# y transposed by DMA transposes on SyncE's queue instead of by TensorE and a copy on VectorE, in a two-layer hybrid decoder on eight cores

## The chip, the cores and the metric

The kernel runs on 8 cores of one Trainium2 chip. Each core computes one of the eight sequences of the batch and shares nothing with the others. The metric is the device time of the slowest core in microseconds, so less is better.

## What is computed

Every core takes x (2048 tokens by 1024 channels) through two layers, and a final RMS norm. A layer has a mixer and a gated feed-forward part. The mixer, cut to what matters here:

```
h = rms_norm(x) * (1 + scale1) + shift1
proj = h @ w_in
y_pool = causal multi-scale pooling of proj's first 256 columns   # 256 columns
y_ret  = silu(r_g) * head_rms(chunkwise_retention(rq, rk, rv))    # 384 columns
y_gla  = silu(g_g) * head_rms(chunked_gla(gq, gk, gv, log_alpha)) # 384 columns
mixed  = concat([y_pool, y_ret, y_gla]) @ w_out
x      = x + gate1 * mixed
```

The last two parts of y, 768 columns together, are what the change is about.

## The kernel before

The tokens of a core are taken in 16 chunks of 128, two chunks making a duo of 256. In the mixer the five engines each run a hand-written program with one call for each t from -2 (or 0) to 17: `pe_iter` on TensorE, `dve_iter` on VectorE, `act_iter` on ScalarE, `pool_iter` on GpSimd. Iteration t attends to chunk t (scores, output, norm and gate), projects chunk t+1, and does a quarter-by-quarter output projection of an earlier duo. Engines meet only through semaphores, and each engine runs its own instructions strictly in the order in which they are written.

The values o of chunk t leave TensorE with the 128 tokens on the partitions. VectorE divides them by their head norm (L1431) and multiplies them by the gates into `ybuf`, 128 tokens by 768 channels in bf16 (L1438, semaphore `v_y`). The output projection contracts over channels, so it needs y with channels on the partitions. Before the change TensorE transposes the six 128x128 blocks of `ybuf` into a PSUM bank (L895, `p_yt`), and VectorE copies them at the end of its iteration into `yT` (L1454, `v_yt`). `yT` has two halves of 256 tokens, one for each duo; the two channel blocks of the pooling part are put there by ScalarE (`a_pm`).

The output projection is `pe_wo` (L744): eight 16-matmul pieces for one duo, spread over two iterations. Of the duo of chunks t-2 and t-1, for even t, iterations t and t+1 do two pieces each. The piece `pe_wo(e, l, t, 0)` stands early in an iteration, right behind the scores (L770) and one small matmul (L778), and it is the first reader of both chunks' y. An even iteration therefore needs what VectorE made in the iteration just before it, while an odd one needs only what the iteration before already used. The order on TensorE from the point where the y of chunk t exists to that piece is: transposes of q and k (L722), projection for the retention gate (L735), the transposes of y (L895), two pooling matmuls (L899), projection for the other gate (L735), and then iteration t+1 with scores (L770), L778 and `pe_wo`.

SyncE has no arithmetic here and issues DMAs only, in one program: the first modulation weights, x (`sp_x`, 1 MB each), five blocks of `w_out` through two staging buffers (L436, each waiting for ScalarE to have scaled an earlier one, `a_wo`), in layer 0 the last four parts of x, between the layers 48 loads of `ada_t` (L414), and at the end the output. The second staging buffer of `w_out` lies in the second half of `yT`. GpSimd issues the other loads, among them three 256 KB loads of `ada_w` for most iterations of layer 0. In the last three iterations of a layer's mixer the statistics of the second norm (L730) and its application on VectorE (L1381) come in, and TensorE begins the feed-forward part's first matmuls (L926).

Of the kernel before, what the change touches and what calls it, by code (L numbers as in the profile page):

```python
# [139 lines left out]
def build(nc):  # L140
# [190 lines left out]
    d_wd = [Tally(nc, "d_wd_%d" % i) for i in range(3)]  # L331
    d_wda = Tally(nc, "d_wda")
    d_wdx = [Tally(nc, "d_wdx_%d" % i) for i in range(5)]
    d_crow = Tally(nc, "d_crow"); d_adar = [Tally(nc, "d_adar_%d" % i) for i in range(3)]
    d_out = [Tally(nc, "d_out_%d" % i) for i in range(2)]
    d_outb = Tally(nc, "d_outb")

    def sems(text):
        return [Tally(nc, n) for n in text.split()]

    (p_mod, p_st, p_ga, p_sc, p_gl, p_wo, p_cs, p_ds, p_o, p_qkr, p_v, p_u, p_qkg, p_pool, p_tr, p_gr, p_pm, p_gg, p_yt,
     p_n2st, p_up, p_dn, p_ost) = sems(
        "p_mod p_st p_ga p_sc p_gl p_wo p_cs p_ds p_o p_qkr p_v p_u p_qkg p_pool p_tr p_gr p_pm p_gg p_yt "
        "p_n2st p_up p_dn p_ost")

    (a_crow, a_am, a_c, a_hi, a_trig, a_sq, a_ln, a_rstd, a_ga, a_e1, a_sph, a_spb, a_eb, a_sqo, a_v, a_ls, a_rs, a_u, a_pool, a_sgr, a_pm, a_sgg, a_wo,
# [1 line left out]
        "a_crow a_am a_c a_hi a_trig a_sq a_ln a_rstd a_ga a_e1 a_sph a_spb a_eb a_sqo a_v a_ls a_rs a_u a_pool a_sgr a_pm a_sgg a_wo "  # L348
        "a_n2sq a_n2ln a_n2rs a_y a_silu a_osq a_oln a_ors")

    (v_cst, v_cp, v_lo, v_trig, v_ch, v_mod, v_der, v_zero, v_gc, v_mk, v_x, v_tmp, v_rb, v_rot, v_ss, v_qkg, v_y1, v_y, v_tr, v_h, v_yt,
     v_n2, v_hal, v_conv, v_dn, v_ob) = sems(
        "v_cst v_cp v_lo v_trig v_ch v_mod v_der v_zero v_gc v_mk v_x v_tmp v_rb v_rot v_ss v_qkg v_y1 v_y v_tr v_h v_yt "
        "v_n2 v_hal v_conv v_dn v_ob")

    g_h2, g_am, g_zero, g_F, g_sp, g_ps, g_sqs, g_n1, g_R, g_rbf, g_kp, g_n2, g_act, g_last = sems("g_h2 g_am g_zero g_F g_sp g_ps g_sqs g_n1 g_R g_rbf g_kp g_n2 g_act g_last")
# [31 lines left out]


    T6 = ps[6].bitcast(BF16).rearrange("p (q t) -> p q t", q=8)  # L390
    Y7 = ps[7][:, 0:384].bitcast(BF16).rearrange("p (i t) -> p i t", i=6)
    O01 = ps01[:, :].rearrange("p (b c) -> p b c", b=2)[:, :, 0:384]
    S01 = ps01[:, :].rearrange("p (b c) -> p b c", b=2)[:, :, 384:512]
    V23 = ps23[:, :].rearrange("p (b c) -> p b c", b=2)[:, :, 0:384]
# [8 lines left out]
    def sp_x(e, i):  # L403
        d_xin[i].up(e.dma_start(out=X[:, i].rearrange("p k t -> p (k t)"), in_=xT[i]), 16)


    def sp_adar(e):
# [3 lines left out]
        for i in range(48):  # L411
            if i >= 3:
                e.wait_ge(a_am.sem, i - 2)
            d_adar[i % 3].up(e.dma_start(out=adar[i % 3], in_=ada_t[i]), 16)  # L414

    def sp_program():
        e = nc.sync
        d_cols.up(e.dma_start(out=cols, in_=cols_d), 16)
        d_tab.up(e.dma_start(out=posi, in_=pos_d), 16)
        d_tab.up(e.dma_start(out=ctab, in_=ctab_d), 16)  # L420
        for jc in range(16):
            if jc >= 8:
                e.wait_ge(v_lo.sem, jc - 7)
            d_mod32[jc % 8].up(e.dma_start(out=modring32[jc % 8], in_=ada_w[0, jc]), 16)
        e.wait_ge(d_winr[KC - 2].sem, 16)
        for l in range(2):
            if l == 1:
                sp_adar(e)
                e.wait_ge(p_dn.sem, 32); e.wait_ge(v_dn.sem, 32)
            if l == 0:  # L430
                e.wait_ge(p_mod.sem, 16)
            for i, k in enumerate(WSC):
                if l == 0 and i in (2, 4):
                    sp_x(e, i // 2 + 1)
                e.wait_ge(a_wo.sem, nn(5 * l + i - 1))
                d_wst[i % 2].up(e.dma_start(out=wst[i % 2], in_=w_out[l][k * 128:(k + 1) * 128, :]), 16)  # L436
            if l == 0:
                for i in range(4, 8):
                    e.wait_ge(v_h.sem, i - 2)
                    sp_x(e, i)  # L440
        for i in range(8):
            e.wait_ge(v_ob.sem, i + 1)
            d_out[i % 2].up(e.dma_start(out=outT[i, :, 0:8 * FBW[i]], in_=ob[:, i % 2, 0:8 * FBW[i]]), 16)
        e.wait_ge(v_ob.sem, 9)
        d_out[0].up(e.dma_start(out=outT[7, :, 1024:1536], in_=ob[:, 0, 0:512]), 16)
        e.wait_ge(d_out[0].sem, 16 * 5)
        e.wait_ge(d_out[1].sem, 16 * 4)
# [309 lines left out]
    def pe_iter(e, l, t):  # L757
# [26 lines left out]
        if in_w(t):  # L784
            du = (t - 2) // 2
            if t == 2:
                e.wait_ge(d_wout.sem, 48 * (l + 1)); e.wait_ge(a_wo.sem, 5 * (l + 1))
            e.wait_ge(v_yt.sem, 16 * l + 2 * du + 2); e.wait_ge(a_pm.sem, 16 * l + 2 * du + 2)
            e.wait_ge(v_qkg.sem, 16 * l + min(t, 15) + 1)
            e.wait_ge(a_pm.sem, 16 * l + min(t, 16))  # L790
            if not in_c(t):
                e.wait_ge(v_x.sem, n_x(l, t - 1, 0))
            pe_wo(e, l, t, 0)

        if len(mods(l, t)):
            e.wait_ge(v_mod.sem, 2)
            e.wait_ge(v_yt.sem, nn(g))
            for i in mods(l, t):
                e.wait_ge(d_mod[i % 3].sem, 16 * (i // 3 + 1))
                pe_mod(e, MODPS(i), modring[i % 3], cact)  # L800

        if in_t(t):
            e.wait_ge(v_yt.sem, nn(g))
            e.wait_ge(a_v.sem, g + 1); e.wait_ge(g_kp.sem, g + 1)
            for q in range(4):
                for h in range(2):
                    ins = e.matmul(ps[7][:, 96 * q:96 * q + 96], kpad[:, 2 * q + h, :], v[:, 96 * (2 * q + h):96 * (2 * q + h) + 96],
                                   start=(h == 0), stop=(h == 1))
# [81 lines left out]
            pe_ga(e, ga_duo(t), ps[5])  # L890

        if in_t(t):
            e.wait_ge(v_y.sem, g + 1); e.wait_ge(a_pool.sem, g + 1)
            for i in range(6):
                ins = e.transpose(Y7[:, i, :], ybuf[:, 128 * i:128 * i + 128], ident)  # L895
            p_yt.up(ins)
            e.wait_ge(a_pm.sem, g); e.wait_ge(v_x.sem, n_x(l, t, 0))
            for a in range(2):
                ins = e.matmul(ps[4][:, 256 + 128 * a:384 + 128 * a], PWblk[:, a, :], pooledT[:, a, :], start=True, stop=True)  # L899
            p_pm.up(ins)  # L900
            if t == 15:
                e.wait_ge(v_y1.sem, 16 * (l + 1))
                pe_up_first(e, l, 1)
# [488 lines left out]
    def dve_iter(e, l, t):  # L1392
# [41 lines left out]
            e.wait_ge(p_qkg.sem, n + 1); e.wait_ge(a_eb.sem, n + 1)  # L1434
            v_qkg.up(e.tensor_tensor(qkt[:, 8:16, 0:48], ps[4][:, 0:384].rearrange("p (c d) -> p c d", c=8), ebn.rearrange("p (c d) -> p c d", c=8), ALU.mult))  # L1435
        if in_t(t):
            e.wait_ge(v_y1.sem, g + 1); e.wait_ge(a_sgr.sem, g + 1); e.wait_ge(a_sgg.sem, g + 1); e.wait_ge(p_yt.sem, g)
            v_y.up(e.tensor_tensor(ybuf, sqO, sg[:, t % 2], ALU.mult))  # L1438
        if in_w(t):
            dve_wo(e, l, t, 1)  # L1440
        if in_c(t):
# [3 lines left out]
            for h in range(2):  # L1445
                ins = e.tensor_copy(qz[64 * h:64 * h + 64, :, h, :].rearrange("p (a q) t -> p a q t", a=2), T6v[64 * h:64 * h + 64, :, 0])
            v_tr.up(ins)
        if in_t(t):
            e.wait_ge(p_yt.sem, g + 1)
            if t == 2:  # L1450
                e.wait_ge(a_wo.sem, 5 * l + 4)
            if t >= 4:
                e.wait_ge(p_wo.sem, n_wo(l, 2 * (t // 2) - 1, 1))
            v_yt.up(e.tensor_copy(yT[:, t // 2 % 2, 2:8, 128 * (t % 2):128 * (t % 2) + 128], Y7))  # L1454

    def dve_ffn(e, l):

# [79 lines left out]
```

## Time and profile before

| what | value |
|---|---|
| median of 3 runs | 1598.4 us (1597.32 to 1650.32) |
| the profiled execution's own time | 1598.23 us |
| its span, slowest core (4) | 1597.0 us |
| spans of the 8 cores | 1583.8 to 1597.0 us |
| TensorE busy | 1470.5 us, 92% |
| VectorE busy | 991.5 us, 62% |
| mixer of layer 0 | about 90 to 360 us |
| mixer of layer 1 | about 850 to 1120 us |

The span is the time from the first to the last instruction on the core; what lies around it is 1.2 us. TensorE's busy time counts a matmul from its start to its modelled end, so neighbouring matmuls overlap; the step from one group's start to the next one's start is what a group costs. Positions in the trace are microseconds from the span's start.

### The profile page before, as it was taken

What the parts mean: (1) busy time and instruction counts of PE and PEld (TensorE: products, weight loads), DVE (VectorE), ACT (ScalarE), POOL (GpSimd) and SP (SyncE); (2) the same over time, 40 slices, a digit from 0 to 9 for tenths busy, and PEclk for the clock granted to TensorE, in tenths of its full rate; (3) what the DMA queues carried; (4) which work ended last, traced back from release to release, by engine and by line L of the source; (5) the groups of instructions that cost most, each with busy time, mean ns of one, the idle gap of its engine ahead of it and who ended that gap; (6) DMA issues with size and microseconds to landing.
All of it is one profiled execution on the core that took longest, in us unless ns stands there. A gap on an engine that the chain in (4) does not pass through costs nothing.

```text
span 1597.0 us, 29592 instructions; the slowest of 8 cores (1583.8 to 1597.0 us)
## 1 busy us (share of the span) xinstructions
PE 1470.5 (92%) x10154; PEld 849.7 (53%) x10239; DVE 991.5 (62%) x1368; ACT 822.8 (52%) x1419; POOL 811.7 (51%) x714
## 2 busy tenths in 40 slices
PE   0479999989999999999897999998999999999998
PEld 0357777764444444444345677776444444444457
DVE  6556776777777327776125677677777632777545
ACT  3365566655666317776116566664554420666432
POOL 3456665565776446776544555556334450334301
PEclk9989999999999999999999999999999999999999
DMA  9973441028767448774781000002644542644362
GB/s 278 187 177 68 77 78 15 2 45 166 155 150 153 81 107 151 150 154 94 134 159 44 2 2 1 2 2 41 103 76 73 79 88 44 109 76 74 48 170 107
DMA packets 40273, 148.60 MB, mean 93 GB/s; under 512 B 5568, under 2 KB 5824, under 8 KB 38208
## 3 DMA queue, kind: packets, MB, share of 16 engines
q0 software_dynamic: 26304, 90.31, 35.2%
q1 hardware_dynamic: 13392, 54.03, 10.5%
q10 hardware_dynamic: 432, 2.36, 0.4%
q8 instruction: 87, 1.43, 0.4%
q14 instruction: 58, 0.48, 0.1%
HBM read 228.58 MB, written 8.39 MB: 148 GB/s over the span
## 4 chain that ended last, share of the span: by engine, by line
PE 73%; DMA 8%; DVE 8%; issue 4%; ACT 4%; POOL 2%; DVEq 0%; ACTq 0%; SPq 0%; POOLq 0%
PE ps L945 35%; PE ps L735 12%; PE ps L965 11%; PE ps L744 5%; PE ps L1024 3%; DMA arena<-w_up 2%; DMA arena<-w_in 2%; DMA arena<-ada_w 2%; DVE arena L1406 1%; PE ps L722 1%; DMA arena<-w_down 1%; DVE arena L1428 1%; PE ps L730 1%; DVE arena L1424 1%; DMA arena<-ada_t 1%
## 5 line engine op out<-in xcount | busy, mean ns | idle before, releaser
L945 PE MATMUL ps<-arena 128*128 128x512 bf16 x2728 | 598.8, 380 | 7.0 <-DMA arena<-w_up 2.7
L945 PEld LDWEIGHTS ps<-arena 128*128 128x128 bf16 x2784 | 272.0, 98 | 333.0 <-issue 5.4
L614 POOL TENSOR_TENSOR arena<-arena 128x1024 bf16<-128x1024 f32 x88 | 207.2, 2354 | 275.2 <-ACT arena L1249 275.2
L1490 DVE SCALAR_TENSOR_TENSOR arena<-ps,arena 128x1023 f32<-128x1023 f32 x176 | 225.7, 1283 | 149.7 <-ACT arena L1241 149.6
L735 PE MATMUL ps<-arena 128*128 128x384 bf16 (+1 forms) x1736 | 297.6, 325 | 1.4 <-ACT arena L1125 1.1
L1491 DVE SCALAR_TENSOR_TENSOR arena<-ps,arena 128x1022 f32<-128x1022 f32 x176 | 225.5, 1281 | 18.4
L735 PEld LDWEIGHTS ps<-arena 128*128 128x128 bf16 x1736 | 166.2, 99 | 89.8 <-issue 8.0
L1241 ACT ACTIVATE arena<-ps,arena 128x1022 f32<-128x1022 f32 (+1 forms) x176 | 212.1, 1205 | 0.2 <-issue 0.2
L965 PE MATMUL ps<-arena 128*128 128x512 bf16 x904 | 201.6, 381 | 6.5 <-DMA arena<-w_down 4.9
L1510 DVE SCALAR_TENSOR_TENSOR arena<-ps,arena 128x512 f32<-128x512 f32 (+2 forms) x80 | 50.7, 642 | 219.2 <-PE ps L965 157.0
L965 PEld LDWEIGHTS ps<-arena 128*128 128x128 bf16 x924 | 90.5, 98 | 114.2 <-issue 8.3
L744 PE MATMUL ps<-arena 128*128 128x256 bf16 x1024 | 123.7, 276 | 9.7 <-ACT arena L1180 6.5
L1240 ACT ACTIVATE arena<-ps,arena 128x1 f32<-128x1 f32 x176 | 52.3, 347 | 145.6 <-PE ps L945 145.6
L600 POOL TENSOR_TENSOR arena<-arena 128x1024 f32<-128x1024 f32 x48 | 112.9, 2360 | 12.9 <-DMA arena<-ada_t 10.3
L744 PEld LDWEIGHTS ps<-arena 128*128 128x128 bf16 x1024 | 100.3, 99 | 26.0 <-issue 10.7
L1249 ACT ACTIVATE arena<-arena 128x1024 f32<-128x1024 f32 x88 | 93.0, 1056 | 13.9 <-DVE arena L1491 13.9
L530 POOL TENSOR_TENSOR arena<-arena 128x2048 f32<-128x2048 f32 x16 | 73.7, 4605 | 24.0 <-DVE arena L1381 15.0
L577 POOL COPY arena<-arena 128x192 bf16<-128x192 bf16 x64 | 34.1, 560 | 99.9 <-DVE arena L1435 99.9
L1237 ACT COPY arena<-ps 128x2 f32<-128x2 f32 x88 | 14.2, 162 | 133.9 <-PE ps L945 133.9
L1390 DVE SCALAR_TENSOR_TENSOR arena<-ps,arena 128x256 f32<-128x256 f32 x128 | 55.4, 476 | 34.8 <-PE ps L744 34.8
L1245 ACT ACTIVATE arena<-arena 128x1024 f32<-128x1024 f32 x48 | 50.7, 1057 | 45.3 <-POOL arena L600 45.3
L1024 PE MATMUL ps<-arena 128*128 128x128 bf16 (+2 forms) x657 | 70.3, 268 | 2.8 <-DMA arena<-w_down 2.5
(189 smaller groups left out, 1895.7 us busy)
## 6 DMA issues: line engine op xcount, KB each, us to landing
arena<-w_up POOLq DMA_DIRECT2D x88, 512.0 KB, 6.5
arena<-ada_t SPq DMA_DIRECT2D x48, 512.0 KB, 4.1
arena<-w_down POOLq DMA_DIRECT2D x32, 704.0 KB, 9.4
arena<-w_in POOLq DMA_DIRECT2D x16, 644.0 KB, 19.2
arena<-ada_w SPq DMA_DIRECT2D x16, 512.0 KB, 15.6
arena<-ada_w POOLq DMA_DIRECT2D x32, 256.0 KB, 6.7
outT<-arena SPq DMA_DIRECT2D x7, 1024.0 KB, 3.9
arena<-xT SPq DMA_DIRECT2D x6, 1024.0 KB, 7.1
```

The costliest lines, as they stand in the source:

```text
L530: g_n2.up(e.tensor_tensor(dst, X[:, du], rstd.unsqueeze(1).broadcast_to([128, KC, 256]), ALU.mult))
L600: g_am.up(e.tensor_tensor(adar[i % 3], adar[i % 3], crow, ALU.mult))
L614: g_act.up(e.tensor_tensor(actb[:, j, :], Y[:, j % 2, 0, :], Y[:, j % 2, 1, :], ALU.mult))
L735: ins = e.matmul(ps[bank][:, 0:c1 - c0], hT[:, c // 2 % 2, k, 128 * (c % 2):128 * (c % 2) + 128], Win[:, k, c0:c1], start=(k == 0), stop=( ...
L744: ins = e.matmul(ps[4 + b][:, 256 * i:256 * i + 256], Wout[:, k, (m0 + i) * 128:(m0 + i + 1) * 128], yT[:, (t - 2) // 2 % 2, k, :], start= ...
L945: ins = e.matmul(pair(u)[:, 512 * tb:512 * tb + 512], wu[:, J % 3, k, 128 * q:128 * q + 128], src[:, k, :], start=(k == 0), stop=(k == KC ...
L965: ins = e.matmul(ps[6 + tb], w[:, j, :], actb[:, j, 512 * tb:512 * tb + 512], start=(j == 0), stop=(j == NJ - 1))
L1024: ins = e.matmul(b[:, 0:w_], w[:, j, :], actb[:, j, c0:c0 + w_], start=(j == 0), stop=(j == NJ - 1))
L1241: a_y.up(e.activation(Y[:, j % 2, q, 2 * hf:1024], pair(u)[:, 2 * hf:1024], AF.Identity, bias=col(("cb", l), ch, 1), scale=c2))
L1249: a_silu.up(e.activation(Y[:, J % 2, 1, :], Y[:, J % 2, 1, :], AF.Silu))
L1490: chain(e, e.scalar_tensor_tensor(Yb[:, 1:1024], P[:, 0:1023], col(("cw", l), 44 + ch, 1), Yb[:, 1:1024], ALU.mult, ALU.add))
L1491: v_conv.up(e.scalar_tensor_tensor(Yb[:, 2:1024], P[:, 0:1022], col(("cw", l), ch, 1), Yb[:, 2:1024], ALU.mult, ALU.add))
```

## The change

The six transposes on TensorE and the copy on VectorE are gone, and with them the semaphores `p_yt` and `v_yt` and the view `Y7` of PSUM bank 7. In their place SyncE waits for `v_y` of the chunk (and for the half of `yT` to be free) and issues six DMA transposes, each of one 128x128 bf16 block, from `ybuf` straight to its place in `yT`. They count on a new semaphore `d_yt`, 16 for each, 96 for each chunk. `pe_wo` waits for `d_yt` of both chunks of its duo. VectorE waits for `d_yt` of the chunk before ahead of writing `ybuf` again. Where TensorE waited for `v_yt` or `v_y` to reuse bank 7, it now waits for `a_pool`, ScalarE's read of that bank. In layer 0 the loads of the last four parts of x move in between: part t/2+4 behind the transposes of chunks 0, 2, 4 and 6.

```diff
+    def sp_yt(e, l, t):
+        e.wait_ge(v_y.sem, 16 * l + t + 1)
+        if t == 2:
+            e.wait_ge(a_wo.sem, 5 * l + 4)
+        if t >= 4:
+            e.wait_ge(p_wo.sem, n_wo(l, 2 * (t // 2) - 1, 1))
+        for i in range(6):
+            d_yt.up(e.dma_start_transpose(out=yT[:, t // 2 % 2, 2 + i, 128 * (t % 2):128 * (t % 2) + 128], in_=ybuf[:, 128 * i:128 * i + 128]), 16)
...
-            if l == 0:
-                for i in range(4, 8):
-                    e.wait_ge(v_h.sem, i - 2)
-                    sp_x(e, i)
+            for t in range(16):
+                sp_yt(e, l, t)
+                if l == 0 and t in (0, 2, 4, 6):
+                    e.wait_ge(v_h.sem, t // 2 + 2)
+                    sp_x(e, t // 2 + 4)
...
-            e.wait_ge(v_yt.sem, 16 * l + 2 * du + 2); e.wait_ge(a_pm.sem, 16 * l + 2 * du + 2)
+            e.wait_ge(d_yt.sem, 96 * (16 * l + 2 * du + 2)); e.wait_ge(a_pm.sem, 16 * l + 2 * du + 2)
...
-            e.wait_ge(v_yt.sem, nn(g))
+            e.wait_ge(a_pool.sem, nn(g))
...
-            e.wait_ge(v_y.sem, g + 1); e.wait_ge(a_pool.sem, g + 1)
-            for i in range(6):
-                ins = e.transpose(Y7[:, i, :], ybuf[:, 128 * i:128 * i + 128], ident)
-            p_yt.up(ins)
+            e.wait_ge(a_pool.sem, g + 1)
...
-            e.wait_ge(v_y1.sem, g + 1); e.wait_ge(a_sgr.sem, g + 1); e.wait_ge(a_sgg.sem, g + 1); e.wait_ge(p_yt.sem, g)
+            e.wait_ge(v_y1.sem, g + 1); e.wait_ge(a_sgr.sem, g + 1); e.wait_ge(a_sgg.sem, g + 1); e.wait_ge(d_yt.sem, 96 * g)
             v_y.up(e.tensor_tensor(ybuf, sqO, sg[:, t % 2], ALU.mult))
...
-        if in_t(t):
-            e.wait_ge(p_yt.sem, g + 1)
-            if t == 2:
-                e.wait_ge(a_wo.sem, 5 * l + 4)
-            if t >= 4:
-                e.wait_ge(p_wo.sem, n_wo(l, 2 * (t // 2) - 1, 1))
-            v_yt.up(e.tensor_copy(yT[:, t // 2 % 2, 2:8, 128 * (t % 2):128 * (t % 2) + 128], Y7))
```

## Rows read from the trace of the kernel before

**Rows 1.** Busy time by stretches: us, each engine's busy time, TensorE's clock, DMA share, GB/s.

```profile
130.00:260.00 130.00, 129.74 (x1424) 99.00 (x1423) 92.06 (x175) 79.65 (x168) 84.68 (x103) 1.00 0.44 73
915.00:1090.00 175.00, 170.00 (x1674) 127.83 (x1672) 127.01 (x233) 108.37 (x228) 101.79 (x111) 1.00 0.01 2
```

**Rows 2.** TensorE in order of time, odd iteration 11 of layer 0 into 12: start, us.

```profile
283.59 0.61 PE L722 MATMUL ps<-arena 128*128 128x128 bf16 x8
284.03 1.46 PE L735 MATMUL ps<-arena 128*128 128x384 bf16 x8
285.33 0.50 PE L895 MATMUL ps<-arena 128*128 128x128 bf16 x6
285.67 0.28 PE L899 MATMUL ps<-arena 128*128 128x128 bf16 x2
285.78 1.46 PE L735 MATMUL ps<-arena 128*128 128x384 bf16 x8
287.60 1.91 PE L744 MATMUL ps<-arena 128*128 128x256 bf16 x16
289.34 0.51 PE L807 MATMUL ps<-arena 128*128 128x96 bf16 x8
...
290.36 2.76 PE L735 MATMUL ps<-arena 128*128 128x384 bf16 x16
```

**Rows 3.** VectorE in the same stretch, and its write of ybuf for chunk 10.

```profile
267.49 0.95 DVE L1438 TENSOR_TENSOR arena<-arena 128x768 bf16<-128x768 f32 x1
...
283.09 0.95 DVE L1438 TENSOR_TENSOR arena<-arena 128x768 bf16<-128x768 f32 x1
286.00 0.56 DVE L1454 COPY arena<-ps 128x768 bf16<-128x768 bf16 x1
287.79 1.23 DVE L1398 TENSOR_TENSOR arena<-ps,arena 128x1024 bf16<-128x1024 f32 x1 [1.22 <-PE ps L770]
```

**Rows 4.** DMA issues: KB each, median us to landing.

```profile
arena<-pos SPq DMA_DIRECT2D x1, 8.0 KB, 2.5
arena<-pool_w POOLq DMA_DIRECT2D x8, 8.0 KB, 3.8
arena<-ada_w POOLq DMA_DIRECT2D x32, 256.0 KB, 6.7
```

**Rows 5.** SyncE's queue in order of time: start and length of the issuing.

```profile
1.49 0.42 SPq L419 DMA_DIRECT2D arena<-pos  x1
105.51 0.33 SPq L436 DMA_DIRECT2D arena<-w_out  x1
105.92 0.38 SPq L404 DMA_DIRECT2D arena<-xT  x1
831.11 36.63 SPq L436 DMA_DIRECT2D arena<-w_out  x5
```

**Rows 6.** VectorE's writes of ybuf for chunk 1 of both layers.

```profile
116.15 0.95 DVE L1438 TENSOR_TENSOR arena<-arena 128x768 bf16<-128x768 f32 x1
877.14 0.95 DVE L1438 TENSOR_TENSOR arena<-arena 128x768 bf16<-128x768 f32 x1
```

**Rows 7.** TensorE at iteration 2 of both layers, and at iteration 3 of layer 1.

```profile
123.77 3.02 PE L744 MATMUL ps<-arena 128*128 128x256 bf16 x16 [3.22 <-ACT arena L1180]
...
884.82 2.89 PE L744 MATMUL ps<-arena 128*128 128x256 bf16 x16 [3.27 <-ACT arena L1180]
887.50 0.85 PE L807 MATMUL ps<-arena 128*128 128x96 bf16 x8
...
889.22 2.76 PE L735 MATMUL ps<-arena 128*128 128x384 bf16 x16
...
902.21 1.91 PE L744 MATMUL ps<-arena 128*128 128x256 bf16 x16
903.96 0.50 PE L807 MATMUL ps<-arena 128*128 128x96 bf16 x8
```

**Rows 8.** TensorE's granted clock behind that wait, and in iteration 3.

```profile
884.80:889.00 4.20, 4.18 (x35) 0.59 0.00 0
904.00:908.00 4.00, 4.00 (x50) 1.00 0.02 4
```

**Rows 9.** TensorE at the end of layer 0's mixer.

```profile
352.30 3.66 PE L744 MATMUL ps<-arena 128*128 128x256 bf16 x32
357.55 3.65 PE L744 MATMUL ps<-arena 128*128 128x256 bf16 x32 [1.60 <-DVE arena L1390]
```

**Rows 10.** VectorE in the same stretch.

```profile
348.87 0.96 DVE L1438 TENSOR_TENSOR arena<-arena 128x768 bf16<-128x768 f32 x1 [0.31 <-DVE arena L1431]
356.54 1.65 DVE L1390 SCALAR_TENSOR_TENSOR arena<-ps,arena 128x256 f32<-128x256 f32 x4
```

More of the change, by code:

```diff
@@ L333, in build @@
     d_wdx = [Tally(nc, "d_wdx_%d" % i) for i in range(5)]
-    d_crow = Tally(nc, "d_crow"); d_adar = [Tally(nc, "d_adar_%d" % i) for i in range(3)]
+    d_yt = Tally(nc, "d_yt"); d_crow = Tally(nc, "d_crow"); d_adar = [Tally(nc, "d_adar_%d" % i) for i in range(3)]
     d_out = [Tally(nc, "d_out_%d" % i) for i in range(2)]
@@ L339, in sems @@
         return [Tally(nc, n) for n in text.split()]
-    (p_mod, p_st, p_ga, p_sc, p_gl, p_wo, p_cs, p_ds, p_o, p_qkr, p_v, p_u, p_qkg, p_pool, p_tr, p_gr, p_pm, p_gg, p_yt,
+    (p_mod, p_st, p_ga, p_sc, p_gl, p_wo, p_cs, p_ds, p_o, p_qkr, p_v, p_u, p_qkg, p_pool, p_tr, p_gr, p_pm, p_gg,
      p_n2st, p_up, p_dn, p_ost) = sems(
-        "p_mod p_st p_ga p_sc p_gl p_wo p_cs p_ds p_o p_qkr p_v p_u p_qkg p_pool p_tr p_gr p_pm p_gg p_yt "
+        "p_mod p_st p_ga p_sc p_gl p_wo p_cs p_ds p_o p_qkr p_v p_u p_qkg p_pool p_tr p_gr p_pm p_gg "
         "p_n2st p_up p_dn p_ost")
@@ L349, in build @@
         "a_n2sq a_n2ln a_n2rs a_y a_silu a_osq a_oln a_ors")
-    (v_cst, v_cp, v_lo, v_trig, v_ch, v_mod, v_der, v_zero, v_gc, v_mk, v_x, v_tmp, v_rb, v_rot, v_ss, v_qkg, v_y1, v_y, v_tr, v_h, v_yt,
+    (v_cst, v_cp, v_lo, v_trig, v_ch, v_mod, v_der, v_zero, v_gc, v_mk, v_x, v_tmp, v_rb, v_rot, v_ss, v_qkg, v_y1, v_y, v_tr, v_h,
      v_n2, v_hal, v_conv, v_dn, v_ob) = sems(
-        "v_cst v_cp v_lo v_trig v_ch v_mod v_der v_zero v_gc v_mk v_x v_tmp v_rb v_rot v_ss v_qkg v_y1 v_y v_tr v_h v_yt "
+        "v_cst v_cp v_lo v_trig v_ch v_mod v_der v_zero v_gc v_mk v_x v_tmp v_rb v_rot v_ss v_qkg v_y1 v_y v_tr v_h "
         "v_n2 v_hal v_conv v_dn v_ob")
@@ L390, in build @@
     T6 = ps[6].bitcast(BF16).rearrange("p (q t) -> p q t", q=8)
-    Y7 = ps[7][:, 0:384].bitcast(BF16).rearrange("p (i t) -> p i t", i=6)
     O01 = ps01[:, :].rearrange("p (b c) -> p b c", b=2)[:, :, 0:384]
@@ L802, in pe_iter @@
         if in_t(t):
-            e.wait_ge(v_yt.sem, nn(g))
+            e.wait_ge(a_pool.sem, nn(g))
             e.wait_ge(a_v.sem, g + 1); e.wait_ge(g_kp.sem, g + 1)
```

## The prediction

> **What bounds the kernel now.** I began with the page's busy shares and its chain that ended last, which both point to TensorE, then took the busy time by stretches for the two mixers, since the change touches nothing else. In the steady part of layer 0's mixer TensorE is busy 129.74 of 130 us, and in layer 1's 170.0 of 175, while no other engine passes 127 [rows 1]. So in the mixers the time is TensorE's instruction stream, and anything that takes instructions out of it, or makes it stand still, moves the end one for one. The second view is the order of time on TensorE and on VectorE around the place of the change [rows 2, 3]. The reader should look there at two things: how long the transposes take in the stream, and how much time lies between the end of VectorE's write of ybuf and the first output matmul that needs it.
>
> **What is removed.** From the start of the six transposes to the start of the next group pass 0.34 us (285.33 to 285.67) [rows 2]. There are 16 chunks in each of 2 layers, so 32 x 0.34 = 10.9 us leave the bounding engine. The copy on VectorE, 0.56 us, is hidden: right behind it VectorE waits 1.22 us for the scores [rows 3], so its 32 x 0.56 us are worth nothing while TensorE is the bound. The reused-bank waits move from v_yt to ScalarE's earlier read of the same bank; that read ends before y_pool's matmuls, so this costs nothing. All that can be gained is 10.9 us, 0.7%.
>
> **What is added: a DMA round trip into a gap of 3.2 us.** The y of chunk 11 is written at 283.09 + 0.95 = 284.04, and the first pe_wo of iteration 12 starts at 287.60, 3.56 us later [rows 2, 3]. Without the transposes that start comes 0.34 earlier, so the slack is 3.22 us. It is so in every even iteration; an odd iteration's pe_wo needs nothing new. Call D the time from the end of VectorE's write to the landing of the sixth DMA transpose. Whenever D is over 3.2 us, TensorE stands at the wait of pe_wo, and queued behind it are all matmuls of the iteration; VectorE then waits for pe_wo's result, and GpSimd and ScalarE for both, so nothing makes it good.
>
> **How long D is.** No row of the trace shows a transpose by DMA, nor a copy from SBUF to SBUF. The nearest small transfer on this queue is the load of the positions, 8 KB, 2.5 us to landing [rows 4]; another small one, from GpSimd's queue, has a median of 3.8 [rows 4]. Issuing takes SyncE 0.33 to 0.42 us for a plain transfer [rows 5]. With six in a row, D = 2.5 + 5 g, where g is the distance at which they finish. The lower end of g is the plain issue, 0.42: D = 4.6 us. The upper end is that each transpose only begins when the one before has landed, 2.5: D = 15.0 us. Neither row is nearer to the case than the other: the bytes (32 KB each) are few, but the pieces are small, with 128 rows of 256 B, and each block has to be cut and turned. I take the geometric middle of 0.42 and 2.5, g = 1.02, hence D = 7.6 us.
>
> The Trainium skill, "Advanced Engine Details and Errata", section "X-Bar Transpose (TRN2)", says that such transposes run as fast as regular DMAs; by that rule the lower end would hold, and it is the first rival below. Against it, the page "DMA: Bandwidth & Descriptors", on the fast descriptor generation, gives 631 sequencer cycles for a small transpose on earlier generations, and for a transpose within SBUF one push for every tile, 32 cycles each for a large one. No row here shows either.
>
> **The sum at D = 7.6.**
> - Even iterations 4 to 14, six in a layer, twelve in all: 7.6 - 3.2 = 4.4 us each, 52.8 us.
> - Iteration 2: here TensorE already waits 3.22 and 3.27 us for ScalarE's scaling of w_out. The wait ends at 123.77, 6.67 us behind the end of the write at 117.10; in layer 1 it is 884.82 against 878.09 [rows 6, 7]. With all shifted by 0.3 there is cover of about 6.3 us, so 1.3 us each, 2.6 in both.
> - Iteration 16, the first one without projections: y of chunk 15 is ready at 348.87 + 0.95 = 349.8 [rows 10]. pe_wo's first half takes 1.75, but VectorE applies its result only from 356.54 on, because the second norm keeps it [rows 10]. So the wait costs 349.8 + D + 1.75 - 356.54 = D - 5.0 = 2.6 us a layer, 5.2 in both, although TensorE idles longer.
> - The clock. Behind the waits of 3.22 and 3.27 us the same 16 matmuls of pe_wo take 3.02 and 2.89 instead of 1.91 us [rows 7], and the granted clock of 884.8 to 889 is 0.59, down to its lower level of 1.2 GHz for most of that stretch, against 1.00 later [rows 8]. From the start of that pe_wo to that of the projection behind it pass 889.22 - 884.82 = 4.40 us. Of these pe_wo to L807 takes 2.68 against 1.75 in iteration 3, and L807 to the projection 1.72 [rows 7] against 1.02 in iteration 12 [rows 2]. That is 0.93 + 0.70, or 1.6 us for a dip. Twelve new waits, of 4.4 us each, are longer than these two, so I charge 12 x 1.6 = 19 us. Waits of 1.60 us leave no mark: the 32 matmuls behind one take 3.65 us, as the 32 before it took 3.66 [rows 9].
> - Removed: 10.9 us.
>
> 52.8 + 2.6 + 5.2 + 19 - 10.9 = +69 us. The profiled execution took 1598.2 us, the median is 1598.4, so the two stand for one another, and the forecast is 1668 us, 4.3% slower.
>
> **Edits that I cost at nothing.** VectorE's next write of ybuf waits for d_yt of the chunk before. From the end of chunk 10's write to the start of chunk 11's pass 283.09 - 268.44 = 14.65 us [rows 3], so D has to be over that for this to bite. The cover is thinner at the start: SyncE gets to chunk 0's transposes only behind the last w_out load, at 105.9 in layer 0 and 831.11 + 36.63 = 867.7 in layer 1 [rows 5], and chunk 1 is written at 116.15 and 877.14 [rows 6], so from D = 9.4 or 10.2 us on these add the excess. The loads of x behind chunks 0, 2, 4 and 6 are waited for by a v_h of the same iteration, which comes earlier than that iteration's v_y, and SyncE holds nothing else for 15 us; their megabyte lies between two sets of transposes. Behind the mixer SyncE starts ada_t only after chunk 15's six, but that queue waits for the second norm on VectorE anyway, later than v_y of chunk 15. What I can't exclude is that GpSimd's loads in layer 0, when the DMA engines are busy 0.44 of the time [rows 1], stretch D there: 256 KB of them need 6.7 us [rows 4]. Two microseconds on four to six even iterations would be +8 to +12 us; I leave it out of the sum and in the range.
>
> **The rivals.**
> - Short queue: the six finish at the rate of plain issues, D = 4.6 us. Then 12 x 1.4 = 17 us of waits, no dip of the clock, nothing at iterations 2 and 16, less 10.9: +6 us, 1604 us. For it: few bytes, an idle queue, and in layer 1 DMA engines with nothing to do (share 0.01) [rows 1]. Against it: six small transfers with a turn in each, and a landing row that is for a load without one. This case reaches to D of about 6.5, where the change costs 2%.
> - Not slower: D is under 3.2 + 10.9 / 12 = 4.1 us, so the waits cost less than the removed instructions. At full cover, D of 3.2 or less, 1587 us. Its mechanism is that all of the round trip lies under the 3.2 us of gate projection and scores, and it decides in favour from a landing in 4.1 us. Against it stands that even one small load takes 2.5 us [rows 4], which leaves 0.3 us for each of the other five, less than one plain issue.
> - One at a time: g = 2.5, D = 15.0. Waits 12 x 11.8 = 142, iteration 2 gives 2 x 8.7 = 17, iteration 16 gives 2 x 10 = 20, the clock 19, the late start of chunk 0 some 10, less 10.9: +197, 1795 us. It would follow if the transposes share one path that takes one block at a time.
> - Bound by pieces: if a block's transposition breaks into many small writes, D passes 14.6 us and VectorE's own wait for ybuf limits every iteration, not only the even ones. From there each further microsecond of D costs 32, so that 18 us give 1595 + 197 + 100, about 1890 us.
> - That the change does not do what it says would show as TensorE or VectorE still doing the work; the diff leaves no such instruction, so it gets no chance of its own.
>
> **Chances.** Forecast case, D between 6.5 and 11 us, 1632 to 1730 us: 0.40. Short queue, 1597 to 1632: 0.22. Not slower than before: 0.04. One at a time, 1730 to 1810: 0.26. Bound by pieces: 0.08. The range from 1600 to 1820 leaves out the not slower case, the edge of the short one, and the last. What a measurement of this kernel can tell from no change is about 2%, 32 us. Faster by more than that can't come from 10.9 us: 0.01. Within 2% are the short queue and the not slower case: 0.26, of which I take 0.25 for the edge. Slower: 0.74.
>
> **What would show it.** In the profile after, pe_wo's line (L744's successor) should have idle time before it, released by a DMA from arena to arena, some 4.4 us at each even iteration from 4 to 14, and none at odd ones. The groups of the transposes and of the copy should be gone. The granted clock should dip behind these waits. The DMA issues should show 192 transposes on SyncE's queue, with about 1 us from one to the next. The prediction is wrong in size if the distance g is not 1 us: each 0.1 us of it is worth about 6 to 8 us of time. It is wrong in kind if VectorE waits for the DMAs ahead of its write of ybuf, or if other loads' landing times grow because of the small pieces.

## The result and the profile after

The changed kernel takes 1712.05 us (median of 4 runs, 1709.2 to 1712.43). Against the kernel before the ratio is 1.0711, with a 95% interval of 1.0685 to 1.0737, so it is 7.1% slower. Its profiled execution has a span of 1711.2 us on core 4, where the one before had 1597.0: 114 us more, where the forecast had 69. For the runs named e6, e7 and e9 to e12 the granted clock of one die was lower than the other's in some or all of the executions, so what is told of them is the time of the slowest core of die 0 (cores 0 to 3) where that die was the undisturbed one, beside that of the kernel before on the same chip: 1594.1 us for e6 and e7, and 1636.3 us for e9 to e12, where die 0 too was granted only 0.96 of the full clock and not 0.99.

The first view is TensorE in order of time, from iteration 9 of layer 0 into iteration 10. It lies at the same time as the stretch that [rows 2] show of before, but that one is iteration 11 into 12: by then the changed kernel is two iterations behind. Both go from an odd iteration into an even one.

```profile
284.68 1.46 PE L744 MATMUL ps<-arena 128*128 128x384 bf16 x8
285.98 0.28 PE L905 MATMUL ps<-arena 128*128 128x128 bf16 x2
286.09 1.46 PE L744 MATMUL ps<-arena 128*128 128x384 bf16 x8
287.39 0.60 PE L779 MATMUL ps<-arena 128*128 128x256 bf16 x4
287.83 0.25 PE L787 MATMUL ps<-arena 128*128 128x192 bf16 x1
293.88 3.57 PE L753 MATMUL ps<-arena 128*128 128x256 bf16 x16 [5.80 <-DMA arena<-arena]
297.24 0.61 PE L671 MATMUL ps<-arena 128*128 128x1 bf16 x16
```

The group of the transposes is gone between L744 and L905. Then TensorE stands for 5.80 us in front of pe_wo (now L753), released by a DMA from arena to arena. Behind the wait the 16 matmuls take 3.57 us instead of 1.91. The second view is VectorE and SyncE's queue in the same stretch, one fence each.

```profile
283.75 0.95 DVE L1444 TENSOR_TENSOR arena<-arena 128x768 bf16<-128x768 f32 x1
...
297.56 0.88 DVE L1396 SCALAR_TENSOR_TENSOR arena<-ps,arena 128x256 f32<-128x256 f32 x2 [8.23 <-PE ps L753]
```

```profile
284.82 7.47 SPq L422 DMA_TRANSPOSE arena<-arena  x6
```

VectorE ends its write of ybuf at 284.70, the six transposes hold SyncE's queue from 284.82 for 7.47 us, and pe_wo starts at 293.88. So D, from the end of the write to the start that it releases, is 9.18 us. What a single one takes is in the view of the line L422: the time on the queue (ns, least, median, most) and from issue to landing.

```profile
L422 SPq DMA_TRANSPOSE arena<-arena x192: 1094/1232/2737, 107.3 to 1221.1; - x192
...
  PE ps L753: 112.8, 16
  DVE arena L1444: 16.4, 3
...
DMA to landing us min/median/max: 2.2/2.4/12.7
```

A transpose holds the queue 1.23 us; the landing of 2.4 us counts from its issue. 5 x 1.23 + 2.4 and the 0.1 us to the first issue are 8.7 us. This is D as the prediction defines it, up to the landing: the sixth is issued at 291.1 and lands at about 293.5. What fills the last 0.4 us until pe_wo starts no view shows. In all, TensorE waits 112.8 us for these DMAs, in 16 waits, one for each even iteration of 2 to 16 in two layers. Odd iterations have none. The clock behind such a wait, and behind the same iteration's second step of pe_wo, in front of which there is no wait (stretch, busy times, granted clock, DMA share, GB/s), to set beside [rows 8]:

```profile
293.90:298.00 4.10, 4.10 (x37) 3.10 (x38) 0.44 (x2) 0.00 (x0) 0.00 (x0) 0.50 0.00 0
306.20:310.00 3.80, 3.80 (x41) 2.92 (x39) 3.65 (x7) 3.67 (x5) 2.04 (x3) 1.00 0.02 4
```

The third view is the end of layer 0's mixer, which in the kernel before is [rows 9, 10]. First TensorE, then VectorE, then GpSimd.

```profile
401.15 1.89 PE L932 MATMUL ps<-arena 128*128 128x512 bf16 x8
416.85 8.39 PE L753 MATMUL ps<-arena 128*128 128x256 bf16 x50 [13.81 <-DMA arena<-arena]
```

```profile
399.26 0.96 DVE L1437 TENSOR_TENSOR arena<-ps,arena 128x768 f32<-128x768 f32 x1 [1.20 <-ACT arena L1142]
406.53 0.96 DVE L1444 TENSOR_TENSOR arena<-arena 128x768 bf16<-128x768 f32 x1 [6.31 <-DMA arena<-arena]
...
420.53 0.88 DVE L1396 SCALAR_TENSOR_TENSOR arena<-ps,arena 128x256 f32<-128x256 f32 x2 [9.68 <-PE ps L753]
```

```profile
391.85 1.68 POOL L499 DMA_DIRECT2D arena<-w_up  x3 [2.92 <-PE ps L744]
```

GpSimd starts three 512 KB loads of w_up at 391.85. The last three transposes of chunk 14 are issued behind them, and then the six of chunk 15:

```profile
L422 SPq DMA_TRANSPOSE arena<-arena x3: 1233/1244/2552, 392.2 to 396.1; - x3
...
DMA to landing us min/median/max: 10.3/11.4/12.7
```

```profile
L422 SPq DMA_TRANSPOSE arena<-arena x6: 1094/1232/1233, 407.6 to 413.8; - x6
...
DMA to landing us min/median/max: 2.2/2.4/2.4
```

So it is chunk 14's transposes that land late, 10.3 to 12.7 us after their issue, while chunk 15's are as fast as anywhere. VectorE waits 6.31 us before it may write chunk 15's y into ybuf, the usual D follows, and TensorE waits 13.81 us for both; in layer 1 the same waits are 4.3 and 12.65 us.

The same happens once more, at the start of layer 0. SyncE issues chunk 0's six transposes from 107.30 to 114.3, GpSimd issues three 256 KB loads of ada_w at 112.33, and the last transpose takes 8.2 us to land. Here are VectorE's write of chunk 1 and, behind it, TensorE's scores of iteration 2:

```profile
122.58 1.13 DVE L1444 TENSOR_TENSOR arena<-arena 128x768 bf16<-128x768 f32 x1 [5.78 <-DMA arena<-arena]
```

```profile
125.17 0.64 PE L779 MATMUL ps<-arena 128*128 128x256 bf16 x4 [4.91 <-DVE arena L1452]
132.87 3.34 PE L753 MATMUL ps<-arena 128*128 128x256 bf16 x16 [6.90 <-DMA arena<-arena]
```

These three are all of VectorE's waits for the transposes, 16.4 us. In the steady part there is none.

### The profile page after: what moved, and what is told of

The parts are those of the page before. It is cut to its first block, busy times and chain, and to the rows that moved or that the text cites. A ratio compares the mean times of both kernels' runs of the same rounds, so it can differ in the third digit from the quotient of the medians.

```text
span 1711.2 us, 29421 instructions; the slowest of 8 cores (1690.5 to 1711.2 us)
## 1 busy us (share of the span) xinstructions
PE 1491.8 (87%) x10047; PEld 852.9 (50%) x10047; DVE 957.2 (56%) x1336; ACT 823.0 (48%) x1419; POOL 808.4 (47%) x714
## 4 chain that ended last, share of the span: by engine, by line
PE 69%; DMA 9%; SPq 7%; DVE 5%; issue 4%; ACT 4%; POOL 2%; DVEq 0%; ACTq 0%; POOLq 0%
PE ps L951 35%; PE ps L971 10%; PE ps L744 9%; SPq L422 7%; PE ps L753 6%; DMA arena<-arena 4%; PE ps L1030 3%; DMA arena<-w_in 2%; DMA arena<-ada_w 1%; DVE arena L1444 1%; DMA arena<-w_down 1%; DVE arena L1434 1%; PE ps L816 1%; DMA arena<-ada_t 1%; ACT arena L1134 1%
## 5 line engine op out<-in xcount | busy, mean ns | idle before, releaser
L951 PEld LDWEIGHTS ps<-arena 128*128 128x128 bf16 x2784 | 272.1, 98 | 330.2 <-issue 2.6
L744 PE MATMUL ps<-arena 128*128 128x384 bf16 (+1 forms) x1736 | 296.1, 324 | 1.3 <-ACT arena L1131 1.1
L753 PE MATMUL ps<-arena 128*128 128x256 bf16 x1024 | 148.1, 309 | 112.8 <-DMA arena<-arena 112.8
L1490 DVE SCALAR_TENSOR_TENSOR arena<-ps,arena 128x1022 f32<-128x1022 f32 x176 | 225.5, 1281 | 19.4 <-DVE arena L1489 1.4
L744 PEld LDWEIGHTS ps<-arena 128*128 128x128 bf16 x1736 | 165.6, 99 | 89.4 <-issue 8.7
L753 PEld LDWEIGHTS ps<-arena 128*128 128x128 bf16 x1024 | 111.3, 110 | 143.4 <-issue 117.0
L971 PEld LDWEIGHTS ps<-arena 128*128 128x128 bf16 x924 | 90.6, 98 | 112.7 <-issue 7.0
L609 POOL TENSOR_TENSOR arena<-arena 128x1024 f32<-128x1024 f32 x48 | 113.1, 2363 | 11.1 <-DMA arena<-ada_t 8.5
L1129 ACT ACTIVATE arena<-ps,arena 128x192 f32<-128x192 f32 x32 | 13.5, 421 | 209.3 <-PE ps L763 178.6
L1255 ACT ACTIVATE arena<-arena 128x1024 f32<-128x1024 f32 x88 | 93.0, 1056 | 13.9 <-DVE arena L1490 13.9
L572 POOL TENSOR_TENSOR arena<-arena 128x384 f32<-128x384 f32 x32 | 26.7, 835 | 124.5 <-DVE arena L1423 124.4
```

The source lines that it names most:

```text
L609: g_am.up(e.tensor_tensor(adar[i % 3], adar[i % 3], crow, ALU.mult))
L744: ins = e.matmul(ps[bank][:, 0:c1 - c0], hT[:, c // 2 % 2, k, 128 * (c % 2):128 * (c % 2) + 128], Win[:, k, c0:c1], start=(k == 0), stop=( ...
L753: ins = e.matmul(ps[4 + b][:, 256 * i:256 * i + 256], Wout[:, k, (m0 + i) * 128:(m0 + i + 1) * 128], yT[:, (t - 2) // 2 % 2, k, :], start= ...
L951: ins = e.matmul(pair(u)[:, 512 * tb:512 * tb + 512], wu[:, J % 3, k, 128 * q:128 * q + 128], src[:, k, :], start=(k == 0), stop=(k == KC ...
L971: ins = e.matmul(ps[6 + tb], w[:, j, :], actb[:, j, 512 * tb:512 * tb + 512], start=(j == 0), stop=(j == NJ - 1))
L1255: a_silu.up(e.activation(Y[:, J % 2, 1, :], Y[:, J % 2, 1, :], AF.Silu))
```

## Experiments

The theory is that the time goes into waits of pe_wo at even iterations, that their length is set by the number of DMA instructions, each of which holds SyncE's queue 1.23 us, and that at a layer's end the w_up loads make them longer. The expectations call the number of instructions as the cause theory A, and the transposing itself theory B. The rivals are that the transposing itself takes that time, by block or by bytes; that the round trip within SBUF does; and that the transposes disturb other work.

**e1, one instruction for six blocks.**

```diff
-        for i in range(6):
-            d_yt.up(e.dma_start_transpose(out=yT[:, t // 2 % 2, 2 + i, 128 * (t % 2):128 * (t % 2) + 128], in_=ybuf[:, 128 * i:128 * i + 128]), 16)
+        d_yt.up(e.dma_start_transpose(out=yT[:, t // 2 % 2, 2:8, 128 * (t % 2):128 * (t % 2) + 128], in_=ybuf), 16)
```

with 16 in place of 96 for each chunk in the waits.

> One DMA transpose of 128x768 a chunk in place of six of 128x128, same bytes, same places. Theory A (the wait is made by the number of instructions: each holds SyncE's queue 1.23 us): one issue of about 1.3 us and 2.4 us to landing, so D about 3.7 us, waits of pe_wo of about 0.5 us, no dip of the clock, 1592 to 1602 us. Theory B (the transposing itself takes 1.2 us a block, on the queue or in the data path): the one instruction holds the queue about 7.4 us, D stays at 9.2 us, waits at 5.8 us, 1705 to 1715 us. Between them, if an instruction costs a fixed part and a part for each 16-row tile, D and the time are between.

Measured: 1591.1 us, a ratio to before of 0.9954 (0.9939 to 0.9970). All of the loss is gone, and the kernel is a little faster than the one before. The line of the transpose on SyncE's queue, and then that queue, VectorE and TensorE from iteration 11 into 12:

```profile
L421 SPq DMA_TRANSPOSE arena<-arena x32: 1211/1212/1981, 109.6 to 1099.4; - x32
...
  PE ps L752: 7.5, 3
...
DMA to landing us min/median/max: 2.7/2.8/5.3
```

```profile
285.55 1.21 SPq L421 DMA_TRANSPOSE arena<-arena  x1
```

```profile
284.46 0.95 DVE L1443 TENSOR_TENSOR arena<-arena 128x768 bf16<-128x768 f32 x1
```

```profile
288.55 0.25 PE L786 MATMUL ps<-arena 128*128 128x192 bf16 x1
288.75 1.91 PE L752 MATMUL ps<-arena 128*128 128x256 bf16 x16
```

Six times the data hold the queue as long as one block did, 1.21 us, and land in 2.8 us instead of 2.4. The write of ybuf ends at 285.4, so the landing at about 288.4 comes before pe_wo's start at 288.75, and no wait is shown in front of it. Theory B, the transposing as the cost, falls.

**e2, plain copies in place of transposes.** The edit replaces `dma_start_transpose` by `dma_start` in the loop of six; y is left untransposed.

> The six DMAs of a chunk are plain copies from SBUF to SBUF instead of transposes, so y reaches the output projection untransposed; everything else as in the changed kernel. Theory A and B alike (a transpose is dearer than a plain DMA): issues of 0.35 to 0.45 us, D 4.6 us, waits of 1.4 us, 1600 to 1610 us. Rival (the round trip itself, not the transpose, is dear within SBUF): issues or landing much longer than 0.42 and 2.5 us, and the time stays over 1650 us.

Measured: 1629.0 us, ratio 1.0221 (1.0160 to 1.0283), between the 1600 to 1610 us of the theory and the 1650 us of the rival.

```profile
L422 SPq DMA_DIRECT2D arena<-arena x192: 464/601/1772, 105.5 to 1136.7; - x192
...
  PE ps L753: 36.0, 14
...
DMA to landing us min/median/max: 1.7/1.9/5.6
```

A plain copy within SBUF holds the queue 0.60 us, not the 0.33 to 0.42 of the loads in [rows 5]; so 5 x 0.60 + 1.9 = 4.9 us, and waits of 36 us in all. Six instructions are dear even without a transpose, and a transpose costs double a copy on the queue. The theory's figure for a plain issue was too low, and with it its time. The 36 us less the removed 10.9 are 25 of the 31 us. Another part is the clock: of the twelve waits of iterations 4 to 14, which last 1.7 to 3.2 us, seven have the following 16 matmuls at 2.7 to 3.6 us instead of 1.91, as here in layer 1:

```profile
963.42 3.27 PE L753 MATMUL ps<-arena 128*128 128x256 bf16 x16 [2.30 <-DMA arena<-arena]
```

**e3, only the even chunks 2 to 12 by DMA.** In e3, e4, e9 and e10 a condition on the chunk chooses between both ways; the one for e3 is `t % 2 == 0 and 2 <= t < 14`.

```diff
             for t in range(16):
-                sp_yt(e, l, t)
+                if by_dma(l, t):
+                    sp_yt(e, l, t)
...
             e.wait_ge(a_pool.sem, g + 1)
+            if not by_dma(l, t):
+                e.wait_ge(v_y.sem, g + 1)
+                for i in range(6):
+                    ins = e.transpose(Y7[:, i, :], ybuf[:, 128 * i:128 * i + 128], ident)
+                p_yt.up(ins)
```

> Only the even chunks 2 to 12 of each layer go by six DMA transposes, all others by TensorE and VectorE's copy as before. Theory (the whole cost is the wait of an even iteration for the chunk just before it): no wait of pe_wo for a DMA, clock 0.99, 12 sets of transposes leave TensorE at 0.34 us each, -4 us, 1592 to 1598 us. Rival (the transposes disturb others: loads, SBUF access, GpSimd's loads): a share of the loss stays, 12 of 32 sets of 113 us would be up to +40 us, with longer durations or landing times somewhere.

Measured: ratio 0.9998 (0.9984 to 1.0013). No wait of pe_wo for a DMA is left, though the 72 transposes hold the queue 1.23 us each as before. Six instructions for a chunk bring no wait where the next iteration doesn't want it. The expected 4 us less are not seen, though: the interval ends at 2.6 us less. So the disturbance of other work, the rival, is at most some 6 us (from 4 less to the interval's other end, 2 us more), not the 40 that it could have been.

**e9, only the odd chunks by DMA**, the condition `t % 2 == 1`.

> Only the odd chunks of each layer go by six DMA transposes, the even ones by TensorE and VectorE's copy as before: the counterpart of e3_even_by_dma. Theory (only an odd chunk's y is wanted by the very next iteration): pe_wo waits 5.8 us at each even iteration as in the changed kernel, about 100 us in all; less the end of a layer, where chunk 14 no longer stands ahead of chunk 15 (some 5 us a layer), 1690 to 1710 us. Rival (the cost goes with the number of sets, or SyncE's queue falls behind by running from one chunk into the next): half of 113 us, 1645 to 1665 us.

Measured on die 0: 1745.6 us, where before has 1636.3: +109 us, of an expected 92 to 112, with 16 waits of pe_wo.

```profile
  PE ps L762: 99.8, 16
...
DMA to landing us min/median/max: 2.2/2.3/4.4
```

Half of the sets of transposes carry nearly the whole of the loss (114 us in the changed kernel). With e3 this settles which sets cost. And with chunk 14 on TensorE no transpose lands later than 4.4 us, chunk 15's among them: the late ones of the changed kernel are chunk 14's.

**e4, chunks 14 and 15 by TensorE again**, the condition `t < 14`.

> Chunks 14 and 15 of each layer go by TensorE and VectorE's copy as before, the other 28 by DMA. Theory (at a layer's end the transposes stand beside GpSimd's loads of w_up, land 10 to 13 us late and hold VectorE and then pe_wo): the waits of 13.8 and 12.7 us at iteration 16 and of 6.3 and 4.3 us before ybuf are gone, of some 14 and 11 us about 20 come back after the wait for w_up has returned, 1688 to 1695 us. Rival (these waits lie beside VectorE's second norm anyway): less than 8 us come back, over 1704 us.

Measured: 1694.7 us, ratio 1.0596 (1.0573 to 1.0618), 17.4 us less than the changed kernel, and 85.7 us of waits in 14. **e10, only chunks 14 and 15 by DMA**, `t >= 14`, is its counterpart.

> Only chunks 14 and 15 of each layer go by six DMA transposes: the counterpart of e4_end_by_pe. Theory (at a layer's end they stand beside the loads of w_up): two waits of 12 to 14 us at iteration 16, of which about 3 us a layer are covered by VectorE's second norm, 1612 to 1622 us. Rival (the end costs no more than the forecast's 2.6 us a layer, and e4_end_by_pe's gain was something else): 1600 to 1606 us.

Measured on die 0: 1658.9 against 1636.3 us, +22.6 us, at the upper end of the 14 to 24 us that were expected.

```profile
L430 SPq DMA_TRANSPOSE arena<-arena x24: 1094/1232/2477, 338.7 to 1162.4; - x24
...
  PE ps L762: 26.3, 2
  DVE arena L1458: 9.6, 2
...
DMA to landing us min/median/max: 2.2/2.3/11.1
```

The four last sets of 32 are worth 17 to 23 us, some 5 us each. In layer 0 of e10 the w_up loads start at 341.70; the four transposes of chunk 14 issued from 341.2 to 346.3 land after 6.5 to 11.1 us, and chunk 15's six, issued from 357.0 on, after 2.2 to 2.3. That the loads are the cause is read from this order in time alone; they were not moved away in any run.

**e5, no transposes for chunks 4 to 15.** Chunks 0 to 3 go by TensorE, `sp_yt` issues nothing for the others, and pe_wo waits for `v_y` alone.

> Chunks 0 to 3 of each layer go by TensorE as before; chunks 4 to 15 are not transposed at all (their y is left out, pe_wo reads what is in yT and waits only for v_y). This is what the removal alone is worth. Prediction's term: 24 x 0.34 = 8 us less, about 1590 us. Rival (part of the removed time is only turned into another wait, on VectorE's chain of an even iteration or in the w_up loads behind the mixer): less than 4 us less, 1594 us or more.

Measured: ratio 0.9993 (0.9984 to 1.0002), at most 2.6 us less, not 8, which is the rival's case. In the profile the stretch from pe_wo of iteration 2 to that of iteration 16 is 224.9 us in layer 0 (125.4 to 350.3) where before has 228.5 (123.77 to 352.30), and 221.0 in layer 1 (882.4 to 1103.4) where before has 225.5 (884.82 to 1110.30): 8.1 us less, the 24 x 0.34 of the prediction. Behind iteration 16 some of it is lost again:

```profile
350.26 3.66 PE L760 MATMUL ps<-arena 128*128 128x256 bf16 x32
356.70 3.48 PE L760 MATMUL ps<-arena 128*128 128x256 bf16 x17 [2.78 <-DVE arena L1408]
```

TensorE gets there 2.0 us earlier than in [rows 9] and waits 1.2 us longer, 2.78 instead of 1.60, for VectorE, which the second norm holds. With the same in layer 1 that is 2 us of the 8. Where the other 4 to 5 us are that the stream lost and the timed difference doesn't show is open.

**e6 and e7, three instructions, of one and of two blocks.** In both chunks 0 to 3 go by TensorE. e6 leaves out three of the six blocks (`range(3)`); e7 moves all six:

```diff
-        for i in range(6):
-            d_yt.up(e.dma_start_transpose(out=yT[:, t // 2 % 2, 2 + i, 128 * (t % 2):128 * (t % 2) + 128], in_=ybuf[:, 128 * i:128 * i + 128]), 16)
+        for i in range(3):
+            d_yt.up(e.dma_start_transpose(out=yT[:, t // 2 % 2, 2 + 2 * i:4 + 2 * i, 128 * (t % 2):128 * (t % 2) + 128], in_=ybuf[:, 256 * i:256 * i + 256]), 16)
```

> Chunks 0 to 3 by TensorE; for chunks 4 to 15 only three of the six blocks are moved, by three DMA transposes of 128x128 (the other three are left out). Theory (1.23 us of SyncE's queue for each instruction, whatever its size): D = 0.1 + 2 x 1.23 + 2.4 to 2.7, about 5.1 us, ten waits of about 1.9 us at iterations 6 to 14, some more at iteration 16, less 8 us: 1608 to 1622 us.

> As e6_three_single, but each of the three DMA transposes moves two blocks, 128x256, so all of y is transposed: as many instructions, twice the bytes. Theory (the number of instructions counts): the same distance of 1.2 us, waits within 0.4 us of e6_three_single, times within 5 us of one another. Rival (the size counts as well): the distance of two issues is over 1.5 us, and the time is 10 us or more above e6_three_single.

Measured: e6 1620.0 us on die 0, e7 1623.8 us on the same die (before 1594.1), and 1.0205 (1.0189 to 1.0221) as a ratio for the whole chip. Against before these are 26 and 30 us more, where 10 to 24 had been expected of e6: the time of e6 lies inside its range, the difference just above it. The two are 4 us apart, within the 5 expected. The waits on core 0, e6 first, then e7:

```profile
  DMA arena<-arena: 30.6, 12
```

```profile
  DMA arena<-arena: 31.4, 12
```

Twice the bytes in the same number of instructions change the waits by 0.8 us of 31 and the time by some 4 us.

**e11, twelve instructions of 64x128 for the same bytes.**

```diff
         for i in range(6):
-            d_yt.up(e.dma_start_transpose(out=yT[:, t // 2 % 2, 2 + i, 128 * (t % 2):128 * (t % 2) + 128], in_=ybuf[:, 128 * i:128 * i + 128]), 16)
+            for r in range(2):
+                d_yt.up(e.dma_start_transpose(out=yT[:, t // 2 % 2, 2 + i, 128 * (t % 2) + 64 * r:128 * (t % 2) + 64 * r + 64], in_=ybuf[64 * r:64 * r + 64, 128 * i:128 * i + 128]), 16)
```

> Twelve DMA transposes of 64x128 a chunk in place of six of 128x128: the same bytes, twice the instructions. Theory (1.23 us for each instruction): D = 9.2 + 6 x 1.23 = 16.6 us, waits of pe_wo of 13.2 us at even iterations, VectorE's wait ahead of ybuf of about 2 us at others, 1840 to 1880 us. Rival (the number of 16-row tiles or the bytes count): issue distance of 0.6 us, D near 9 us, 1705 to 1725 us.

Measured on die 0: 1933.2 against 1636.3 us, +297 us, where 242 to 282 had been expected.

```profile
L423 SPq DMA_TRANSPOSE arena<-arena x384: 1088/1228/2521, 106.8 to 1437.2; - x192
...
  PE ps L754: 235.5, 16
  DVE arena L1445: 56.3, 15
```

Half a block holds the queue as long as a block. The waits of pe_wo double, and VectorE's wait ahead of ybuf, which the changed kernel has three times, comes in 15 iterations: with some 16 us to the last landing the write of the next chunk is held too.

**e8, one instruction, but chunks 14 and 15 by TensorE.** e1 still has waits of 3.8 and 3.1 us for the DMA at iteration 16.

> One DMA transpose of 128x768 for each of chunks 0 to 13, and TensorE's transposes with VectorE's copy for chunks 14 and 15, so that no transpose stands beside GpSimd's loads of w_up. If the waits of 3.8 and 3.1 us for the DMA at iteration 16 in e1_one_instr cost what they last, less the 2.6 us for which VectorE's second norm covers them and 1.4 us for the four sets of TensorE's transposes that return: 1586 to 1591 us. If the waits are covered, the same time as e1_one_instr or 1 us more, 1591 to 1593 us.

Measured: 1591.6 us, ratio 0.9979 (0.9968 to 0.9990). It gains nothing over e1: the time is the same, and the ratio, to a kernel before that took 1596.2 us on this chip and 1598.2 on e1's, a little worse. So those waits are covered, or what returns to TensorE outweighs them.

**e12, e1's kernel again.**

> The same kernel as e1_one_instr, in five rounds, to settle how far it lies below the kernel before. If its gain is the removed 10.9 us less 2 us of waits at each layer's end: a ratio of 0.995 to 0.996. If the removal is worth as little as e5_no_transpose shows, and e1_one_instr was favoured by its runs of before: 0.998 to 1.000.

Measured on die 0: 1628.1 us (median of 8, 1627.3 to 1631.9) against 1636.3 (median of 11, 1632.6 to 1640.8), a ratio of 0.995, as in e1. The two sets do not overlap. One transpose for each chunk beats the kernel before, by half a percent, and the changed kernel by 7%.

## Why the prediction went as it did

**The mechanism.** That TensorE's stream is the time of the mixers, that the slack is 3.2 us at even iterations, that VectorE's and GpSimd's work can't make a wait good, and that odd iterations have no wait, all stand in the profile, and e3 and e9 show it by halves. The direction was right, and the time lies in the range. But the forecast was +69 us and the span grew by 114. Where the 114 us lie can be read from the start of pe_wo(t, 0), before and after (us; the last column is the forecast's terms for the same stretch, with its share of the removed work):

| stretch | before | after | longer | forecast |
|---|---|---|---|---|
| to iteration 2 of layer 0 | 123.77 | 132.87 | 9.1 | 0.6 |
| layer 0, 2 to 14 | 200.0 | 242.4 | 42.4 | 31.8 |
| layer 0, 14 to 16 | 28.5 | 41.6 | 13.1 | 1.9 |
| on to iteration 2 of layer 1 | 532.5 | 531.1 | -1.4 | 0.6 |
| layer 1, 2 to 14 | 196.6 | 235.9 | 39.3 | 31.8 |
| layer 1, 14 to 16 | 28.9 | 40.1 | 11.2 | 1.9 |
| to the end | 486.7 | 487.2 | 0.5 | 0 |

So the steady iterations are 18 us over the forecast, iteration 16 is 20 us over it, and the starts of the two mixers 6.5 us.

**D, the step that failed first.** I took the distance g of two transposes as the geometric middle between a plain issue and a full landing, 1.02 us, and D = 7.6. It is 1.23 us, the time for which one instruction holds SyncE's queue, and D is 8.8 us to the landing and 9.18 to pe_wo's start. The twelve waits of iterations 4 to 14 add up to 73.4 us (37.7 in layer 0, where GpSimd issues ada_w loads until 278 us and two waits last 7.0 and 7.6 us, and 35.7 in layer 1), not 52.8: 20.6 us short. The two of iteration 2 are 6.90 and 6.01 us, less the 6.5 that were there before: 6.4 instead of 2.6. What the middle hid is a question that the trace of before couldn't answer and that e1, e6, e7 and e11 do: what g belongs to. It belongs to the instruction, not to the block, the tile or the byte. 64x128, 128x128 and 128x768 all take 1.20 to 1.23 us. The prediction treated the two ends of g as one quantity, and so had no case in which one instruction for six blocks would be the cure.

**Iteration 16, the step that failed in kind.** It had D = 7.6 here as elsewhere, and 5.2 us for both layers. But the start of pe_wo in iteration 14 to the one in iteration 16 takes 41.6 and 40.1 us where before has 28.5 and 28.9, so 24.3 us more, of which some 3 are the clock's dip behind iteration 14's wait. The prediction did weigh GpSimd's ada_w loads against the transposes and put +8 to +12 us into the range for it; it did not look at what GpSimd issues at the layer's end, three w_up loads of 512 KB among the transposes of chunk 14. From the end of chunk 14's write at 388.44 to the landing of its last transpose at about 406.4 pass 18 us, so VectorE's wait ahead of ybuf, which I let begin at D of 14.65 us, is real there (6.3 and 4.3 us). e4 and e10 price the end at 17 and 23 us.

**The start of layer 0, a term put at nothing.** The prediction saw that chunk 0's transposes have less cover, and let them cost from D = 10.2 us on. It took the same D there as elsewhere. They needed some 15 us from the first issue at 107.30 to the last landing at about 122.5, beside the ada_w loads. VectorE's 5.78 us for them became 4.91 us of TensorE's.

**The clock.** 19 us were charged. By the step from pe_wo(t, 0) to pe_wo(t, 1), which is 1.3 to 2.9 us longer than before, iterations 4 to 14 show some 23 us, and the granted clock read behind one of their waits is 0.50, the lower level of 1.2 GHz. The term was nearly right.

**The removed work.** 10.9 us leave TensorE's stream; e5 shows 8.1 of 8 us in the steady part for three quarters of it, and a timed difference of 1.1 us, 2 us of the rest being a longer wait for VectorE behind iteration 16. But e5's small gain is not the worth of the term: e1 and e12, with waits for the DMA left in them, gain 7.1 and 8.2 us, which most of the 10.9 must have reached. Why e5 gains so little is open.

By these figures the terms are 73.4 + 6.4 + 4.9 + 21.3 + 23.4 - 10.9 = 118.5 us, 4 more than the 114 measured. What makes up for the 4 us is at least in part waits that the kernel before had already: it waited in front of L722 for VectorE 13.3 us in 16 waits, the changed one, now L731, 8.1 us in 7.

```profile
PE ps L722 <- DVE arena L1435: 13.3, 16, 1.8
```

```profile
PE ps L731 <- DVE arena L1441: 8.1, 7, 1.6
```

**The rivals.** The short queue needs a plain issue's rate; e2 shows that even plain copies within SBUF don't reach it, at 0.60 us. The prediction gave it no dip of the clock either, and e2 has seven, behind waits of some 2 us. "One at a time" was right in that the transposes follow one another, but what follows is the issuing, at half of its price. The Trainium skill's rule, "Advanced Engine Details and Errata", section "X-Bar Transpose (TRN2)", that a transpose is as fast as a regular DMA, is not what these small ones do: 1.23 against 0.60 us on the queue (L422 of both kernels). As to large data no run sets the two side by side; in e1 six times the data cost a transpose 0.4 us of landing.

## What to carry to other kernels

Price a DMA transpose by the instruction before anything else: give one instruction the whole tile, and put its landing (2.8 us here) against the slack between its source and its first reader. Ask of every chunk which reader wants it first, since only those that are wanted at once pay. And look at what the other queues issue beside it, at a stage's end above all, because there a landing of 2.4 us became 10 to 13.

## What the runs showed of the hardware

- A DMA transpose on SyncE's queue held that queue 1.20 to 1.25 us (medians of the runs) for 64x128, 128x128, 128x256 and 128x768 in bf16, and landed in 2.4, 2.4, 2.4 and 2.8 us.
- A plain DMA of 128 rows of 256 B within SBUF held the queue 0.60 us and landed in 1.9.
- Three transposes issued within 4.3 us behind the start of three 512 KB loads of GpSimd's landed after 10.3 to 12.7 us; the next chunk's six, issued 16 to 22 us behind it, after 2.2 to 2.4.
- Twelve waits of TensorE of 5.5 to 7.6 us were followed by longer steps, and the stretch read behind one of them, 4.1 us, was wholly at the lower clock level, as most of the one behind the 3.27 us wait of before.
